# Other banks and another row order at the hand-over behind the per-layer product stage

### What does this kernel compute?

```python
def first_block(x, p, ...):
    for i in range(DEPTH):                      # 2 layers
        h = rms_norm(x, g_mix[i])
        ...                                     # four mixer branches, gates, w_out
        x = x + merged @ w_out[i]
        x = x + expert_choice_moe(rms_norm(x, g_moe[i]), ...)
        ple_gate = jax.nn.sigmoid(rms_norm(x, g_ple[i]) @ w_ple_gate[i])
        x = x + ple_gate * (p[i] @ w_ple[i])
    return rms_norm(x, g_final)
# then second_block: x = x + fox_mixer(rmsnorm(x, g), ...), FFN, HGRN mixer, FFN
```

### What does the change do?

- `raw_stage` (both layers): the sums of squares are taken behind row 5 of the first tile's third pass and no longer behind row 1 of the second tile; the spread goes behind row 0 of the second tile instead of row 5.
- `PleStart.dve_start`: the reciprocal stands ahead of the second tile's low part; the third tile's low part moves behind the first group's scaling, and the fourth tile's is made at tile 1 as before. The following stage's first high part is issued a little earlier.
- The raw first tile behind the stage gets its order from `first_tile` of the norm: the mixer's mixes the high rows with the low ones, the forgetting attention's takes sums and spread earlier. The plain `RawNorm` keeps the old order.
- The mixer's raw first tile uses banks 3 and 4 instead of 5 and 6.
- The small values are loaded and worked out in the second mixer itself (tiles 2 to 4), no longer in layer 0's product stage.

```diff
@@ Dense.run, scalar
+                    if whole and n == count - 2 and i == len(t.groups) - 1:
+                        ring.high(act, n0 + count)
@@ Dense.run, vector
-                if whole and n + 2 < count or raw and n == lead.tile:
+                if whole and 1 <= n < count - 2 or raw and not whole and n == lead.tile:
                     ring.rest(dve, n0 + n + 2)
                 for i, g in enumerate(t.groups):
                     if whole:
                         lead.scale_sum(dve, first[n] + i, self.bank[first[n] + i])
+                        if n == 0 and i == 0:
+                            ring.rest(dve, n0 + 2)
@@ raw_stage
                     if kt == KT - 1:
                         last.then_inc(*lead.raw_summed.inc())
+                if kt == 5:
+                    lead.sums(pe)
...
-                if kt == 1:
-                    lead.sums(pe)
-                if kt == 5:
+                if kt == 0:
                     lead.spread(pe)
@@ raw_tile_by_rows: the two loops become high(kt) and rest(kt), then
+            lead.first_tile(pe, high, rest)
@@ RawNorm
+    first_banks = (3, 5)
+    def first_tile(self, pe, high, rest):
+        for kt in range(6):
+            high(kt)
+        self.sums(pe)
+        for kt in (6, 7):
+            high(kt)
+        self.spread(pe)
+        for kt in range(KT):
+            rest(kt)
@@ RawFeatureNorm (and RawAddedNorm, the second mixer's)
+    def first_tile(self, pe, high, rest):
+        for kt in range(6):
+            high(kt)
+        for kt in range(3):
+            rest(kt)
+        self.sums(pe)
+        high(6)
+        rest(3)
+        self.spread(pe)
+        high(7)
+        for kt in range(4, KT):
+            rest(kt)
+    def dve_start(self, dve):
+        for kt in range(self.rests_in_tail, KT):
+            self.raw_rest(dve, kt)
+        self.reciprocal(dve)
+        self.ring.rest(dve, self.next)
@@ RawDoubleNorm (the forgetting attention's)
     def act_start(self, act):
         self.square(act, KT - 1)
+        self.root_table(act)
         self.raw_high(act, KT - 1)
-        self.root_table(act)
         self.roots(act)
+    def first_tile(self, pe, high, rest):
+        for kt in range(2):
+            high(kt)
+        self.sums(pe)
+        for kt in range(2, 5):
+            high(kt)
+        self.spread(pe)
+        for kt in range(5, KT):
+            high(kt)
+        for kt in range(KT):
+            rest(kt)
     def dve_start(self, dve):
         self.raw_rest(dve, KT - 2)
+        self.raw_rest(dve, KT - 1)
         DoubleNorm.dve_start(self, dve)
-        self.raw_rest(dve, KT - 1)
@@ mixer
     def side_loads(sp, n):
-        if n == 2 and v.layer.start == 0:
+        if n == 2:
             v.small_values.load(sp)
+        if n == 2 and layer.start == 0:
...
+    v.small_values.wire(tiles, 2)
     if layer.start == 0:
-        v.small_values.wire(tiles, 2)
...
-    dense = Dense(v, None, tiles, banks=v.ps[0:2], ring=v.ring, first_banks=v.ps[5:7] if lead.raw else ())
+    dense = Dense(v, None, tiles, banks=v.ps[0:2], ring=v.ring, first_banks=v.ps[lead.first_banks[0]:lead.first_banks[1]] if lead.raw else ())
@@ PleStart.dve_start
         self.late_squares(dve)
+        self.reciprocal(dve)
         self.ring.rest(dve, self.next)
-        self.reciprocal(dve)
-        self.ring.rest(dve, self.next + 1)
@@ ple
-    if v.next_small:
-        v.next_small.wire(tiles, 1)
-        loads = v.next_small.load_at
```

More of the change, by code:

```diff
@@ L449, in raw_tile_by_rows, with high @@
                 bank_free(pe, first[n] + i)
-            for kt in range(KT):
+            def high(kt):
                 pe.wait_ge(*lead.raw_high_to(kt + 1))
@@ L455, in raw_tile_by_rows, with rest @@
                     pe.matmul(out, w_lo, lead.raw_hi[:, kt, :], start=False, stop=False)
[L456 to L460, removed]
+            def rest(kt):
                 pe.wait_ge(*lead.raw_rest_to(kt + 1))
@@ L695, in __init__ @@
         self.raw_before = self.raw_high_done.made, self.raw_rest_done.made
-    in_tail, rests_in_tail, gathered_in_tail, sums_row, spread_row = 6, 0, 5, 5, 7
+    in_tail, rests_in_tail, gathered_in_tail, first_banks = 6, 0, 5, (3, 5)
     RAW_SIGNALS = ("raw_high", "raw_rest", "raw_summed", "rstd_rows_copied")
@@ L792 @@
 class RawFeatureNorm(RawNorm):
-    behind, in_tail, rests_in_tail, gathered_in_tail, sums_row, spread_row = 1, 7, 6, 7, 5, 7
+    behind, in_tail, rests_in_tail, gathered_in_tail = 1, 7, 6, 7
+    def first_tile(self, pe, high, rest):
[15 more added lines that the diff above has]
+        self.ring.rest(dve, self.next)
 class RawAddedNorm(RawFeatureNorm):
@@ L1005 @@
 class RawDoubleNorm(RawNorm, DoubleNorm):
-    behind, in_tail, rests_in_tail, sums_row, spread_row = 1, 7, 6, 3, 7
+    behind, in_tail, rests_in_tail = 1, 7, 6
     def tail_pe(self, pe, k):
@@ L1135, in load @@
         sp.dma_start(v.w_router[:, :, 0:16], v.io["w_router"][self.layer, :, :].rearrange("a (k p) e -> p (a k) e", p=P)).then_inc(*self.cols_loaded.dma())
-    def load_at(self, sp, n):
-        if n == 2:
-            self.load(sp)
     def wire(self, tiles, at):
@@ L2861, in ple @@
     after = next_norm(sq, dense, range(KT))
-    loads = late_values(v)
-    if v.next_small:
-        v.next_small.wire(tiles, 1)
-        loads = v.next_small.load_at
-    dense.run(lead=lead, tail=after, following=following, after_load=loads)
+    dense.run(lead=lead, tail=after, following=following, after_load=late_values(v) if layer.start == DEPTH - 1 else None)
     return after
@@ L3625, in program @@
                     v.layer = slice(layer, layer + 1)
+                    v.small_values = SmallValues(v, layer)
                     if layer == 0:
-                        v.small_values = SmallValues(v, 0)
                         with v.sig.part():
@@ L3640, in program @@
                         last = layer == DEPTH - 1
-                        v.next_small = None if last else SmallValues(v, layer + 1)
                         if last:
```

### Where does the old version spend its time?

One profiled execution on the slowest core, in us unless ns is written; L12 is line 12 of the kernel. 1 busy time (PEld: TensorE's weight loads), 2 busy tenths in 40 slices (PEclk: granted clock), 3 DMA queues, 4 the chain that ended last, 5 costly groups with the idle time before them and its releaser, 6 DMA issues.

```text
span 3289.0 us, 40539 instructions
## 1 busy us (share of the span) xinstructions
PE 3232.7 (98%) x16642; PEld 2311.8 (70%) x16642; DVE 1705.0 (52%) x2638; ACT 1152.6 (35%) x1796; POOL 79.0 (2%) x78
## 2 busy tenths in 40 slices
PE   8999999999999999999999999999999999999998
PEld 6778886444447778886444448777888888878887
DVE  4775742212146775643222237447666675686665
ACT  5653322000025654322010125455333355453333
POOL 0000000000000000000000000111000010010000
PEclk9999999999999999999999999999999999999999
DMA  6122268999983112267999992421332222222231
GB/s 200 47 64 81 80 248 356 427 427 427 427 352 113 60 57 79 82 252 316 418 427 428 427 384 71 129 75 55 103 102 95 97 90 65 78 90 93 99 99 68
DMA packets 277077, 623.96 MB, mean 190 GB/s; under 512 B 11216, under 2 KB 208624, under 8 KB 228000
## 3 DMA queue, kind: packets, MB, share of 16 engines
q1 hardware_dynamic: 276368, 621.06, 49.9%
q10 hardware_dynamic: 528, 0.32, 0.0%
HBM read 612.93 MB, written 8.42 MB: 189 GB/s over the span
## 4 chain that ended last, share of the span: by engine, by line
PE 87%; DVE 7%; DMA 2%; ACT 2%; issue 1%; POOL 0%; SPq 0%; POOLq 0%; DVEq 0%; ACTq 0%
PE bank L2631 19%; PE bank L531 17%; PE bank L533 17%; PE bank L532 17%; PE bank L2616 4%; DMA expert_w<-in_w_exp_down 2%; DVE w_lo L208 1%; PE bank L1665 1%; PE bank L2671 1%; PE bank L1629 1%; DVE raw_lo L716 1%; ACT w_hi L200 1%; PE bank L2672 1%; PE bank L3054 1%; DVE h_plain L775 1%
## 5 line engine op out<-in xcount | busy, mean ns | idle before, releaser
L531 PE MATMUL bank<-h_hi,w_hi 128*128 128x512 f32 x1688 | 669.5, 397 | 4.6 <-DVE w_lo L208 2.6
L533 PE MATMUL bank<-h_hi,w_lo 128*128 128x512 f32 x1688 | 658.4, 390 | 0.0
L532 PE MATMUL bank<-h_lo,w_hi 128*128 128x512 f32 x1688 | 657.9, 390 | 0.0
L208 DVE TENSOR_TENSOR w_lo<-w_raw,w_hi 128x2048 fp32r<-128x2048 f32 (+3 forms) x209 | 424.0, 2029 | 152.1 <-ACT w_hi L200 151.1
L2631 PE MATMUL bank<-expert_w,gathered 128*64 128x512 f32 x2016 | 443.2, 594 | 4.5 <-DMA expert_w<-in_w_exp_up 4.4
L200 ACT ACTIVATE w_hi<-w_raw 128x2048 fp32r<-128x2048 f32 (+3 forms) x209 | 355.8, 1702 | 247.4 <-PE bank L533 200.9
L531 PEld LDWEIGHTS bank<-h_hi,w_hi 128*128 128x128 f32 x1688 | 317.3, 188 | 85.5 <-issue 16.6
L533 PEld LDWEIGHTS bank<-h_hi,w_lo 128*128 128x128 f32 x1688 | 317.3, 188 | 67.6
L532 PEld LDWEIGHTS bank<-h_lo,w_hi 128*128 128x128 f32 x1688 | 317.6, 188 | 65.2 <-issue 1.9
L2631 PEld LDWEIGHTS bank<-expert_w,gathered 128*64 128x64 f32 x2016 | 141.5, 137 | 284.2 <-issue 269.3
L2631 PE MATMUL bank<-expert_w,hidden_t 128*64 128x512 f32 x1024 | 224.1, 594 | 5.0 <-DMA expert_w<-in_w_exp_down 5.0
(11 more groups left out here) (472 smaller groups left out, 4709.7 us busy)
## 6 DMA issues: line engine op xcount, KB each, us to landing
expert_w<-in_w_exp_up SPq DMA_DIRECT2D x64, 2048.0 KB, 23.0
expert_w<-in_w_exp_gate SPq DMA_DIRECT2D x62, 2048.0 KB, 23.9
expert_w<-in_w_exp_down SPq DMA_DIRECT2D x62, 2048.0 KB, 25.0
w_raw<-in_ffn_w_up SPq DMA_DIRECT2D x44, 1024.0 KB, 5.0
w_raw<-in_w_branch_gate SPq DMA_DIRECT2D x64, 512.0 KB, 3.7
w_raw<-in_ffn_w_down SPq DMA_DIRECT2D x22, 1024.0 KB, 4.8
w_raw<-in_w_in SPq DMA_DIRECT2D x20, 1024.0 KB, 5.1
w_raw<-in_hgrn_w_in SPq DMA_DIRECT2D x16, 1024.0 KB, 5.1
```

The lines of the kernel that those rows point to most:

```text
L208: dve.tensor_tensor(self.w_lo[n % 2][:, 0:e], self.raw[n % self.RAW][:, 0:e], self.w_hi[n % 2][:, 0:e].bitcast(F32), ALU.subtract).then_in ...
L531: pe.matmul(out, st[0], mv[0], start=(j == 0), stop=False)
L532: pe.matmul(out, st[0], mv[1], start=False, stop=False)
L533: last = pe.matmul(out, st[1], mv[0], start=False, stop=(j == len(g.steps) - 1))
```

### How long did it take before?

| | |
|---|---|
| median of 3 runs | 3292.55 us |
| profiled execution | 3291.03 us |
| span of its profile | 3289.0 us |
| TensorE busy (PE) | 3232.7 us, 98% |
| VectorE busy (DVE) | 1705.0 us, 52% |
| ScalarE busy (ACT) | 1152.6 us, 35% |
| mean granted TensorE clock | 0.995 |

### What was predicted before the run?

Where the change acts, the tensor engine was taken to bound the kernel. From 3292.55, less 1 (layer 0), plus 3.6 (layer 1) and 0.5 (small values), came about 3295.6; predicted 3295.5 us, between 3290.0 and 3299.5.

### Faster or slower?

New time over old: 1.003, so close to no change.

The changed kernel takes 3301.64 us (median of six runs, 3296.05 to 3306.78) against 3292.8 us before (six runs beside them, 3287.7 to 3295.19): 8.8 us more, ratio 1.003 with a 95% interval of 1.0021 to 1.004. It is 0.3% slower, clear of the interval, and outside the range of the prediction.

A forecast was written before the change was run, and what follows sets the result against it.

The forecast's parts named there:

- the sums would stand some 2.2 us before the squares: First tile, third pass: row 5 ends about 974.1, partial squares about 976.3 and 977.0, so the tensor engine stands about 2.2 us.
- the root would queue on the scalar engine behind a weight copy: Product stage: the root waits behind the next weight copy, which ends at 981.1; root and reciprocal are done at 981.5.
- the spread wait 1.4 us for it: Second tile, behind row 0 (about 980.1): the spread waits another 1.4 us for root and reciprocal.
- 3.6 us of stalls in each layer: Product stage of both layers: the waits for squares and reciprocal add some 3.6 us of new stalls in each.
- the very wait that the prediction counted as a gain: Layer 0, before the raw tile: other banks take away the idle 3.93 us, which waited for the seventh group's add.
- The gain in layer 0: Hand-over to the raw tile: 3.93 us idle and 1.7 of slow clock go; after stalls and later vector work, 1 booked.
- nothing was to be gained: Layer 1 hand-over: tensor engine busy 14.60 of 14.60 us, so an earlier spread shortens nothing and the 3.6 us stay.
- The small per-layer values: Second mixer: they only move, into slack on both engines; at most a microsecond, 0.5 us booked.

### Why was the prediction wrong?

The main cause of the measured outcome: the change takes the sums of squares, which the norm's root needs, into the first tile of the product stage, ahead of the time at which the vector engine has the squares ready. TensorE then waits 2.1 us, does 2 to 3 us of one-column matmuls (the sums), waits another 0.7 for the reciprocal of the root before it can spread it, and its granted clock falls from 1.00 to 0.50 for some 7 to 10 us, in each of the two layers. With this one part, the earlier sums and spread, put into the kernel before, alone, it took 3304.43 us instead of 3292.53; with this one part taken out of the changed kernel, it took 3288.06. In the profiles of the five kernels with the sums in the first tile the clock fell in both layers, ten places of ten; with the sums once and at their old place it stayed at 1.00 there, four places of four.

- That the sums would stand some 2.2 us before the squares was right: 2.12 us in layer 0 and 2.16 in layer 1.
- That the root would queue on the scalar engine behind a weight copy, and the spread wait 1.4 us for it, was right in kind; the wait is 0.72, because the four matmuls between the tile's end and the spread run at half clock, so TensorE gets there later. With the root put ahead of that copy, the kernel took 3299.70 us, 1.9 less than the changed one, a difference within the noise.
- The step that failed is the price of these waits: 3.6 us of stalls in each layer, taken as their length alone. The first two tiles grew by 7.77 us in layer 0 and 6.27 in layer 1. The waits are 2.8 of each; the other 4.9 and 3.4 us are the clock. The trace of the kernel before had shown a slow clock beside the very wait that the prediction counted as a gain: behind an idle time of 3.93 us the clock was 0.88 over 14.5 us, worth 1.7 us. The slow clock was credited for the wait that goes and not charged for the waits that come. Charged at the same 1.7 us in each layer, the sum would have been about 3299.0 us, closer but still 2.6 short: the falls behind the moved sums cost two to three times as much.
- The gain in layer 0 was expected at the hand-over, where the next stage's first tile waited for the product stage's last adds, and it was priced well: 5.6 us of wait and slow clock, less about one for the vector work that shifts too; 4.89 us were gained there. The net for the layer came out wrong, 2.9 us lost instead of 1 gained, because of the failed step.
- In layer 1 nothing was to be gained, and nothing was: the stretch from the last pass of its second tile to the end of the next stage's first tile kept its length within 0.03 us. The layer passes its whole 6.3 us on, not 3.6.
- The small per-layer values, which the change moves into the second mixer and for which 0.5 us was booked, cost nothing that shows: from the mixer's second tile to the next product stage it is 932.10 us before and 932.85 after, and 931.50 in the changed kernel with the sums put back in the second tile, which has them in the mixer as well. A cost as small as the one booked can't be told from noise: over all eight profiles this stretch lies between 928.41 and 932.85 us, with and without the moved values.

In numbers: the 3.6 us of each layer became 7.77 and 6.27, which is 6.8 us more for both. Less the 0.3 by which the hand-over gained more than was booked and the 0.5 booked for the small values, that is 6.0 us, against the 6.1 by which the measured 3301.64 lies above the predicted 3295.5. That it fits to a tenth is luck, since these are single executions and stretches that the change doesn't touch differ by more.

The Trainium skill, TensorE: Matmul & The Clock Gate, in its part 1 on the clock gate, says that in the kernels measured there the activity monitor's gate stood at half or at full rate and at nothing between. The traces agree: microsecond by microsecond over the two tiles the granted clock reads 0.50 or 1.00 (1.2 or 2.4 GHz), apart from the slices in which it changes, and 512-column matmuls start 0.43 or 0.23 us apart.

One thing stays open: what in the moved sums brings the clock down. The wait ahead of them is not needed for the fall: with nine more matmuls that filled it, the clock still fell behind the sums, and in the kernel before with its one-column matmuls issued twice and no wait at all it fell too. In the kernel before, the same sums once, among full matmuls, left it at 1.00 in both layers. That the clock falls for the wait and the thin matmuls together fits the runs with a real wait, but not quite the one with the filled wait, where one profile shows a fall behind a single set of sums; what made the difference to the kernel before there wasn't found.

### What carries over to other kernels?

A wait put into TensorE's in-order stream cost more here than its length: 2.8 us of waits came with 3.4 to 4.9 us of slow clock. Price the slow clock behind a new wait as well. An idle spot that the trace already has gives a first price, but here it was a low one (1.7 us). Before such an instruction is moved up, compare the end of its last operand with the moment at which the stream gets there; here sums that had fallen on the end of the squares were moved 2.1 us ahead of it. Where a change has a gain and a loss in parts that don't depend on each other, try them apart: here the kernel with the new banks, row orders and moved small values but without the moved sums took 3288.06 us, against 3292.53 before, 4.5 us less (by the interval 0.3 to 6.6).

### What did the runs show of the hardware that was not expected?

- One-column matmuls were followed by a slow clock although the engine was busy: behind 3.69 us of them in a row, with no wait anywhere in the tile, the clock fell to half in both layers, and the second tile took 13.4 us instead of 10.02, 1.8 of it the added matmuls.
- A wait of 1.2 us and a single set of such matmuls behind it, with the sums moved behind the first tile's last row, were followed by a clock of 0.75 and 0.83 over the second tile.
- The same code doesn't always show the same clock. The first tile of the stage behind layer 1 comes right after 24 two-column matmuls (2.73 us in the kernel before). In the kernel before it took 14.69 us at clock 1.00, but 17.46 at 0.83 in the kernel before with the product stage's sums issued twice, whose code is the same in this tile. With the changed order of this tile it took 14.67 us at 1.00 in the changed kernel, but 19.42 at 0.74 in the kernel with the sums put back. Such a fall is worth up to 4.8 us in one execution, as much as one layer's loss of clock here. It came in three of the five profiles with the changed order of this tile and in one of the three with the old; whether the changed order makes it likelier isn't shown.
